# Interleaving eight column groups of the first FFN product with the output projection, on two PSUM banks

**Profile.** The page is one execution under the profiler, slowest core; times in us unless marked ns, Lnnn a source line. Parts: engine busy times, 40 slices in busy tenths (PEclk is TensorE's granted clock), DMA queues, the critical chain, the costliest instruction groups (busy, mean ns, idle before and its releaser), DMA issues.

```text
span 1188.3 us, 20817 instructions; the slowest of 8 cores (1183.2 to 1188.3 us)
## 1 busy us (share of the span) xinstructions
PE 1112.1 (94%) x7304; PEld 564.6 (48%) x7304; DVE 742.6 (62%) x1230; ACT 528.9 (45%) x797; POOL 128.8 (11%) x227
## 2 busy tenths in 40 slices
PE   3799999999879899999999999889999999999996
PEld 2376556665445344544444444434444444444442
DVE  5857777777747643765455457877783248774416
ACT  5528877788846764122211234663431033332021
POOL 0000000001101431000000002540000021000002
PEclk9899999999989999999999999999999999999998
DMA  8559877788722517968777878965557459648433
GB/s 232 146 135 173 149 153 135 155 148 148 110 48 41 87 18 108 117 159 225 198 188 177 230 207 262 311 227 162 151 178 241 143 186 289 198 145 258 164 107 142
DMA packets 95336, 197.55 MB, mean 166 GB/s; under 512 B 39169, under 2 KB 55681, under 8 KB 90370
## 3 DMA queue, kind: packets, MB, share of 16 engines
q1 hardware_dynamic: 86082, 154.28, 42.4%
q0 software_dynamic: 9152, 41.95, 23.5%
HBM read 194.11 MB, written 56.62 MB: 211 GB/s over the span
## 4 chain that ended last, share of the span: by engine, by line
PE 81%; DVE 5%; ACT 4%; issue 4%; DMA 4%; POOL 2%; SPq 0%; DVEq 0%; ACTq 0%; POOLq 0%
PE pst L195 81%; ACT sb_Et L629 2%; DMA sb_gfin<-gains 1%; DMA sb_wva<-w_va 1%; DMA sb_xt<-x 1%; PE pst L199 1%; POOL sb_st L978 1%; POOL sb_st L980 1%; DVE sb_hx L1181 1%; ACT sb_Lr L700 1%; DVE sb_xn L491 0%; DVE sb_sn L1179 0%; DVE sb_xo L992 0%; ACT sb_junk L484 0%; DVE sb_PT L641 0%
## 5 line engine op out<-in xcount | busy, mean ns | idle before, releaser
L629 ACT ACTIVATE sb_Et<-pst 128x1024 bf16<-128x1024 f32 (+1 forms) x160 | 150.3, 973 | 44.7 <-PE pst L195 30.4
L195 PE MATMUL pst<-sb_r,sb_hid 128*128 128x512 bf16 x640 | 139.1, 379 | 0.0
L641 DVE TENSOR_TENSOR sb_PT<-sb_Et,sb_EB 128x1024 bf16<-128x1024 bf16 (+2 forms) x200 | 110.2, 568 | 38.9 <-ACT sb_Et L629 25.4
L195 PE MATMUL pst<-sb_hT,sb_wqk 128*128 128x512 bf16 x512 | 125.8, 392 | 0.9 <-DVE sb_hT L497 0.9
L195 PE MATMUL pst<-sb_merged,sb_r 128*128 128x512 bf16 x512 | 121.4, 379 | 1.2 <-DVE sb_tp L990 1.2
L926 ACT ACTIVATE sb_sg<-pst,sb_small 128x512 f32<-128x512 f32 x64 | 44.0, 687 | 172.7 <-PE pst L195 120.0
L195 PE MATMUL pst<-sb_hT,sb_wg 128*128 128x512 bf16 x512 | 116.7, 379 | 0.0
L1074 ACT ACTIVATE sb_sn<-pst 128x512 f32<-128x512 f32 x96 | 57.0, 597 | 106.3 <-PE pst L195 105.9
L195 PEld LDWEIGHTS pst<-sb_r,sb_hid 128*128 128x128 bf16 x640 | 62.6, 98 | 75.5
L195 PE MATMUL pst<-sb_TB,sb_r 128*128 128x512 bf16 x384 | 94.7, 384 | 0.3 <-DVE sb_hid L1077 0.3
L195 PEld LDWEIGHTS pst<-sb_merged,sb_r 128*128 128x128 bf16 x512 | 50.0, 98 | 61.6 <-issue 2.1
(11 more groups left out here) (117 smaller groups left out, 1600.4 us busy)
## 6 DMA issues: line engine op xcount, KB each, us to landing
w_bf<-w POOLq DMA_DIRECT2D x32, 512.0 KB, 9.5
sb_PB<-w_bf SPq DMA_DIRECT2D x32, 512.0 KB, 6.5
w_comb<-sb_PB SPq DMA_DIRECT2D x32, 512.0 KB, 7.0
sb_r<-w_comb SPq DMA_DIRECT2D x32, 512.0 KB, 3.7
sb_r<-w_comb SPq DMA_DIRECT2D x16, 1024.0 KB, 5.0
sb_r<-w_bf SPq DMA_DIRECT2D x32, 384.0 KB, 3.7
sb_r<-w_bf SPq DMA_DIRECT2D x12, 1024.0 KB, 5.0
sb_xt<-x SPq DMA_DIRECT2D x16, 512.0 KB, 13.0
```

The lines of the kernel that those rows point to most:

```text
L195: e.matmul(out, lhsT=l, rhs=r, start=st, stop=sp, skip_group_check=True))
L629: P.act(lambda e: e.activation(out=et[:, :, 0:W], in_=psall[:, sb:sb + 2, 0:W], func=AF.Exp, scale=0.125), 2 * W, [], [et.key()], [sb, sb ...
L641: P.dve(lambda e: e.tensor_tensor(out=o, in0=i0, in1=i1, op=ALU.mult), n, rk, [pt.key()], rate=2, name="mask")
```

**Timings so far.**

| | us |
|---|---|
| median of 3 runs (lowest, highest) | 1188.21 (1187.93, 1189.23) |
| the profiled execution, its own time | 1189.85 |
| its span on the slowest core (fastest core) | 1188.3 (1183.2) |
| TensorE (PE) busy | 1112.1, 94% |
| VectorE (DVE) busy | 742.6, 62% |
| ScalarE (ACT) busy | 528.9, 45% |
| GpSimd (POOL) busy | 128.8, 11% |
| chain that ended last, share of PE | 81% |

**Computes.**

```python
def reference(x, ...):
    h = rms_norm(x, norm_mix_pre[l])
    z = h @ w_in[l]
    ...                                     # gMLP gating gives y_a, dilated attention gives y_b
    merged = (jax.nn.sigmoid(g_a + b_gate[l, 0]) * (y_a @ w_a_proj[l])
              + jax.nn.sigmoid(g_b + b_gate[l, 1]) * (y_b @ w_b_proj[l]))
    x = x + rms_norm(merged @ w_out[l], norm_mix_post[l])     # output projection
    h = rms_norm(x, norm_ffn_pre[l])
    f = jnp.square(jax.nn.relu(h @ w_ff1[l])) @ w_ff2[l]      # FFN 1, FFN 2; d_ff = 4096
    x = x + rms_norm(f, norm_ffn_post[l])
```

**Patch.** The first eight column groups of the first pass (`s` = 0, `g` < 8) get priorities between those of the output-projection tiles 8 to 15, with half a unit from product to product. They all use the banks 0 and 1, snapshot buffers of their own (`sne`) and four ring slots for their weights. The subtractions and additions on `h2T` that the first pass needs move to just after tile 7. Tile 6 of the output projection uses the banks 0 and 1, the tiles behind it take the pairs (4, 5) and (6, 7) in turn, and their transposes alternate between the banks 2 and 3.

```diff
--- before.py
+++ after.py
@@ -964,7 +964,7 @@
         early = i < NEARLY
         s_, x_ = st[i % 4], xo[xslot[i]]
         junk5, junk6 = junks[0 if early else 1]
-        bb = ((4, 5), (6, 7))[i % 2]
+        bb = (0, 1) if i == 6 else ((4, 5), (6, 7))[(i + (i > 6)) % 2]
         kx = x_.key()
         P.dma("sp", lambda e, i=i, x_=x_: e.dma_start(out=x_[:], in_=toks(x_d, i)), 512e3, f"xo{xslot[i]}", [], [kx], prio=P.prio - 8 if not early else G0 + 120 + i)
         km = [merged.key(None, (128 * i, 128 * i + 128))]
@@ -996,7 +996,7 @@
         rstd(5, 7, EPS)
         P.dve(lambda e, x_=x_, s_=s_, n_=n_: e.scalar_tensor_tensor(out=n_[:], in0=x_[:], scalar=s_[:, 7:8], in1=gpre[:], op0=ALU.mult,
                                                                     op1=ALU.mult), 1024, [kx, s_.key((7, 8)), gpre.key()], [n_.key()])
-        bk = 3
+        bk = 3 if i <= NEARLY else 2 + i % 2
         pbf = ps(bk).bitcast(BF16)
         P.tr([(pbf[:, 128 * kc:128 * kc + 128], n_[:, 128 * kc:128 * kc + 128]) for kc in range(8)], ident[:], [n_.key(), kid], [bk])
         kh = h2T.key(None, (128 * i, 128 * i + 128))
@@ -1014,6 +1014,8 @@
     r2 = [buf(f"r2_{i}", o * K, [8, 512]) for i, o in enumerate(RO)]
     SNO = [144, 146, 148, 150, 128, 130, 132, 134, 136, 138, 140, 142]
     sn = [buf(f"sn{i}", o * K, [512], F32) for i, o in enumerate(SNO)]
+    sne = [buf(f"sne{i}", (108 + 2 * i) * K, [512], F32) for i in range(8)]
+    NMIX = 8
     xb = [buf(f"xi{i}", (176 + 4 * i) * K, [2, 512], F32) for i in range(2)]
     hx = buf("hx", 64 * K, [8, 2, 512], F32)
     xis = [(f"xh{s}_{j}", (lambda a, s=s, j=j: hx[:, 2 * j + a, s, :]), hx[:, 2 * j:2 * j + 2, s, :], hx.key((2 * j, 2 * j + 2), s),
@@ -1029,7 +1031,7 @@
     bset = [0]
 
     def rslot():
-        i = ring[0] % NRING
+        i = ring[0] % NRING if ring[0] >= NMIX else ring[0] % 4
         ring[0] += 1
         return i
 
@@ -1042,7 +1044,7 @@
 
         def tt(o, i0, i1, op, rk, wk, prio, n=2048):
             P.dve(lambda e: e.tensor_tensor(out=o, in0=i0, in1=i1, op=op), n, rk, [wk], prio=prio, rate=2, name="comb")
-        p = LS - 5
+        p = LS - 5 if s else F0 + 4 * 7 + 1.5
         tt(TB[:, 0], h2T[:, 0:4, n2], h2T[:, 0:4, n1], ALU.subtract, [h2T.key(lo, k1), h2T.key(lo, k2)], TB.key(0), p)
         tt(TB[:, 1], h2T[:, 4:8, n2], TB[:, 0], ALU.subtract, [h2T.key(hi, k2), TB.key(0)], TB.key(1), p)
         tt(h2T[:, 0:4, n2], h2T[:, 4:8, n2], h2T[:, 0:4, n2], ALU.subtract, [h2T.key(hi, k2), h2T.key(lo, k2)], h2T.key(lo, k2), p)
@@ -1054,19 +1056,21 @@
         for g in range(16):
             rs = rslot()
             wt = r1[rs]
-            tp0 = LS + 7 * g
+            mix = s == 0 and g < NMIX
+            g0, gd = (F0 + 4 * (8 + g) - 1.5, 0.5) if mix else (LS + 7 * g, 3)
+            tp0 = g0 + 25 if mix else g0
             P.dma("sp", lambda e, g=g, wt=wt: e.dma_start(out=wt[:, 0:3].rearrange("p q k c -> p (q k c)"), in_=w1b_d[g][:, 512:2048]), 0.4e6,
                   f"rg{rs}a", [P.nkey(("w1b", g))], [wt.key((0, 3))], prio=tp0 - 60)
             P.dma("sp", lambda e, g=g, wt=wt: e.dma_start(out=wt[:, 3:7].rearrange("p q k c -> p (q k c)"), in_=w1c_d[g]), 0.5e6,
                   f"rg{rs}b", [P.nkey(("w1c", g))], [wt.key((3, 7))], prio=tp0 - 59.9)
-            bs = bset[0] % 4
-            bset[0] += 1
+            bs = 0 if mix else bset[0] % 4
+            bset[0] += 0 if mix else 1
             ba, bb_ = 2 * bs, 2 * bs + 1
-            s1, u2, u3 = [sn[(3 * g + j + 8) % 12] for j in range(3)]
-
-            def mmp(j, m, r, bk, st, wt=wt):
+            s1, u2, u3 = [sne[(3 * g + j) % 8] if mix else sn[(3 * g + j + 8) % 12] for j in range(3)]
+
+            def mmp(j, m, r, bk, st, wt=wt, g0=g0, gd=gd):
                 f, kr = rhs[r]
-                P.prio = LS + 7 * g + 3 * j
+                P.prio = g0 + gd * j
                 P.pe([(ps(bk), wt[:, m, kc, :], f(kc), st and kc == 0, kc == 3, 512, False) for kc in range(4)], [wt.key(m), kr], [bk], name="ff1")
                 P.prio -= 2.0
 
```

**Estimate beforehand.** VectorE and norm-chain latency, not TensorE, were taken to set the pace where the change acts. From 1188.2 us, at most 10.8 us won and 4 us lost gave 1181.4 us; predicted 1181.5 us, range 1176 to 1190 us.

**After the run.** Run time stayed within half a per cent, down by 0.23%.

The kernel after takes 1186.39 us (median of 20 executions; the profiled one 1186.08 us) against 1189.16 us for the kernel before on the same chips. The ratio is 0.9977, 95% interval 0.9970 to 0.9984: 2.7 us faster, where 6.7 us were forecast. Some executions were disturbed (one die at a lower clock); the ratio leaves them out.

The account below looks back on a forecast made before the run.

Parts of the forecast that it names:

- the 10.8 us of the forecast: Output projection: the most that can come back, 8.9 us of TensorE idle time plus 1.9 us of half clock.
- Norm chains and VectorE, not TensorE, set the pace of the output projection: From 735 to 795 us TensorE is busy 51.1 of 60 us, VectorE 50.8 us; waits end with VectorE results.
- tiles and groups together want clearly less of VectorE than of TensorE: Beside tiles, FFN groups load TensorE fully and VectorE to 78%, so norm chains hide behind FFN matmuls.
- All of the 8.9 us of idle time and 1.9 us of half clock can come back: TensorE's idle time from 735 to 795 us and the half clock after it, at most 10.8 us won.
- The half clock: After the output projection's waits, the first eight FFN matmuls take 3.58 us where full clock takes 1.7 us.
- The shared banks and the end of the stage cost 4 us together: One bank pair makes products wait; after the last tile, groups 8 to 11 get weights and buffers late: 4 us.
- The sum: Whole kernel: 1188.2 - 10.8 + 4 = 1181.4 us.
- The 84 us of TensorE for eight pairs: Output projection: eight pairs of tile and group want about 84 us of TensorE and clearly less of VectorE.
- The slower side: Late evictions on VectorE stall TensorE 1.8 us in each of eight pairs, 14.4 us, time 1192 us; slower: chance 0.16.

**Why the prediction was right in direction and too large.**

The forecast was 1181.5 us, 6.7 us faster; measured were 2.7 us. **The main cause of the measured outcome is that FFN products fill the time in which TensorE had waited for norm chains from about 766 to 800 us: with no group placed, all else as in the change, the kernel took 1190.6 us, 1.0007 of the kernel before. The change can win about 6.6 us in this way, not the 10.8 us of the forecast, because nearly all of the groups' products can't begin before 766 us; and about 4 us of it are lost again, 3.0 of them because the groups 4 to 7, which run almost wholly when the tiles are done, still share one pair of PSUM banks: with these four groups on all bank pairs and nothing else altered it took 1183.5 us, ratio 0.9944.** The loss had been in the forecast, the limit on the gain had not. Part of the 1190.6 us is half clock behind a wait of 4.0 us, so filling the gaps also kept the clock up.

All idle times here are means over the eight cores, if no core is named; "the stretch" is the time from the end of the gate stage (the stage ahead of the output projection) to the end of the run.

- *Norm chains and VectorE, not TensorE, set the pace of the output projection.* Right. The waits that ended last were for VectorE, and TensorE's idle time from 780 to 800 us went from 3.55 to 0.28 us. That tiles and groups together want clearly less of VectorE than of TensorE did not hold everywhere: from 760 to 780 us, where the subtractions now lie, VectorE is busy 19.2 us and TensorE 18.7 us.
- *All of the 8.9 us of idle time and 1.9 us of half clock can come back.* This step failed. It took every gap of the stage as reachable. Behind the first two products a group needs tile 7 and a subtraction behind it, so the next product starts 41 us behind the gate stage, when nine of thirteen tiles have had their products. The kernel before had 3.3 of its 10.0 us of idle time (720 to 800 us) ahead of 766 us, and that part stayed: the products only ran ahead and waited later (idle 1.37 and 1.75 us in the windows 720:745 and 745:760 before, 0.11 and 3.35 after). With the eight groups reading operands that are there from the start, the idle time from 745 to 780 us fell from 4.7 to 1.7 us and the kernel took 1184.2 us, 3.0 us less than the change by the ratios, although the shared banks cost more. Even with the groups 4 to 7 on all bank pairs the gain is 6.6 us, not 10.8, with 3.4 us of idle time left ahead of 766 us. As an estimate, the late start accounts for about 3 us of the difference and the clock (next point) for 1.2; no run has early operands and rotating banks together.
- *The half clock.* The 1.9 us held for the core it was read from, the slowest one. Only three of eight cores had it, so it was worth 0.7 us in the mean, and no core of the changed kernel has it. Nor were these the first eight FFN matmuls: on that core 24 had run before them at full clock.
- *The shared banks and the end of the stage cost 4 us together.* About right in size: the stretch takes 458.7 us, against 454.8 with the groups 4 to 7 on all bank pairs, 3.9 us. Of these 3.0 us lie behind the last tile product and are the banks' (385.4 against 382.4 us from there to the end). The other 1.0 us lies ahead of it, where both kernels have the same order on TensorE and the cores of one kernel differ by up to 3.7 us; what it is stays open. The prediction gave no working for its 4 us, so the close match is in part luck. It named late weights and buffers beside the banks; in the change they cost a wait of 0.7 us on the slowest core and none on three others.
- *The sum.* 10.8 - 4 should have been 6.6 - 3.9 = 2.7 us: the cost was sized well, the amount to win was not. The 84 us of TensorE for eight pairs come out at about 80 us from the prediction's own numbers (8 x 44 matmuls at 0.215 us and eight times 0.44 to 0.61 us of transposes); the sum doesn't use them.
- *The slower side (1.8 us for each of eight pairs).* It did not come: beside tiles the shared banks hardly matter, and the reason is likely that a tile's products stand between those of a group. From 766 to 800 us TensorE idles about 1 us in all. Less than three of the eight groups ran there.

With four groups placed instead of eight, the others on rotating banks as in the kernel before, the kernel took 1181.7 us, ratio 0.9934. That is the forecast time, but by another kernel and without the cost of 4 us, so it doesn't bear the forecast out.

The Trainium skill, "Perfetto Trace Analysis", section "Matmuls", says that independent matmul groups should rotate through different PSUM banks so that the eviction of one overlaps the matmuls of the next. The traces agree for the groups behind the tiles, where leaving four groups on one pair cost 3.0 us; for the groups beside tiles one pair cost little, within the 1 us of idle time from 766 to 800 us.

**What to carry to other kernels.**

Before counting a stage's idle time as a gain, find when the work that is to fill it can first run, and count only the gaps behind that moment. Work placed in the shadow of another stage may use few PSUM banks, but only as many pieces as really fit into the shadow; what is left over should go back to rotating over all banks, since here that one choice was worth 3 of the 6.6 us that could be won. Check in the trace where placed work really ran, not where its priorities say.

**What the runs showed that was not expected.**

- Short stops show only in part as idle: a matmul that started 0.3 us late showed no wait, one that started 1.0 us late showed 0.84. Behind the last tile product the change took 3.0 us more than with rotating banks, while its idle time from 800 to 870 us was only 1.5 us more (1.68 against 0.15). Comparing the time between two fixed events found the rest.
- The clock fell by cores, not by kernels: three cores of the kernel before went to half clock (core 5 at 784 us behind waits of 0.90 and 1.08 us, core 3 at 793 us behind 1.37 and 1.19 us). These three idled 9.5 to 11.2 us from 720 to 800 us; the five others, with 9.7 to 10.2 us, kept 1.00, and core 0 among them had the same four waits as core 3. With one wait of 4.0 us in one piece (no groups placed) all eight fell, to 0.77 in the window 765:780 of the slowest core. What decides between the cores stays open.
- With four groups placed, one weight load that comes late behind the last tile cost no wait while the groups rotated over four bank pairs (382.1 us from the last tile product to the end). With the groups 4 to 7 kept on a single pair this took 393.4 us, 8.1 us more than in the change: TensorE stood 4.17 us for that load and then ran in part at half clock.
